# Prompt attention of one head group in strips of 32 queries against 64 keys per key tile

## The edit

The queries of a tile are rows 0 to 127, which stand for every fourth token. A strip of 32 of these rows needs, in each key tile, its own 32 rows and the 32 before them. The change scores the first group in strips: each strip of 32 queries meets 64 keys of each of the four key tiles, so 256 keys are kept instead of 512 and a unit has 512 columns instead of 768. In the probabilities and the mask, keys n and n+64 share a column. The score columns of strip 2 come in two products. The transposes go from six to four per head. For the value products the first group's values are kept in three layouts: `Vt` holds, for two key tiles at a time, rows 0 to 63 in one half and rows 64 to 127 in the other, and `Vw` holds rows 64 to 95 with 32 to 63, written by four GpSimd copies per pair of heads. The eviction of the values of the first group is split into four ScalarE instructions, and their store into two DMAs.

```diff
--- before.py
+++ after.py
@@ -79,7 +79,9 @@
 ROWS_G = 2 * 39
 YB_EARLY = 3
 UNITS = TILES
-KEYS_P = SEQ + 2 * P
+NEAR = 64
+KEYS_0 = TILES * NEAR
+KEYS_P = KEYS_0 + 2 * P
 KEYS_S = 2 * SEQ + P + GROUPS * NS
 ROT = 8
 LAST_ORDER = (TILES, 0, 1, 2, 3)
@@ -186,6 +188,8 @@
     Vt = r("Vt", [P, 2, TILES, GROUPS, P])
     Kst = r("Kst", [P, 2, TILES, P])
     Kns = r("Kns", [P, 2, P])
+    Vw = r("Vw", [P, 2, 2, P])
+    r.at += 4 * 2 * (SEQ - KEYS_0) * 2 + 2 * TILES * (SEQ - KEYS_0) - 4 * 4 * P
     vf = r("vf", [P, SEQ + P])
     pr = r("pr", [P, 2, KEYS_P])
     pT = r("pT", [P, 2, KEYS_P])
@@ -544,6 +548,8 @@
         if s != slot or not 0 <= c < AC or a >= TILES:
             return None
         return c * UNITS + a, c, a
+
+    NEAR_KEYS = ((0, 0, 0, NEAR), (1, 0, 0, NEAR), (2, 0, NEAR, 32), (3, 0, NEAR, NEAR), (2, 32, 32, 32))
 
     def quarters(src):
 
@@ -745,7 +751,7 @@
                         sp.wait_ge(qb_done, 3 * GROUPS * AC)
                         for k in range(2):
                             sp.wait_ge(k_out[k], 16 * (GROUPS * AC // 2))
-                            sp.wait_ge(v_out[k], 16 * GROUPS * (AC // 2))
+                            sp.wait_ge(v_out[k], 16 * (GROUPS + 1) * (AC // 2))
                     elif w >= 2:
                         user = kv_user(w)
                         if user is None:
@@ -1065,13 +1071,20 @@
                         pe.wait_ge(pt_dve, n)
                     if n >= 2:
                         pe.wait_ge(o_ev, n - 1)
-                    for g in range(GROUPS):
+                    for part, at, first_key, n_keys in NEAR_KEYS:
                         for h in range(2):
                             rows_h = slice(HD * h, HD * h + HD)
-                            out = score[h][:, 0:SEQ] if g == 0 else score[h][:, SEQ + P * (g - 1):SEQ + P * g]
-                            keys = slice(0, SEQ) if g == 0 else slice(P * a, P * a + P)
-                            mm = pe.matmul(out, qT[rows_h, c % 2, g, P * a:P * a + P], kT[rows_h, c % 2, g, keys],
-                                           start=True, stop=True)
+                            out = score[h][32 * part:32 * part + 32, 0:KEYS_0].rearrange("p (r n) -> p r n", n=NEAR)
+                            keys = kT[rows_h, c % 2, 0, 0:SEQ].rearrange("p (r n) -> p r n", n=P)
+                            pe.matmul(out[:, :, at:at + n_keys],
+                                      qT[rows_h, c % 2, 0, P * a + 32 * part:P * a + 32 * part + 32],
+                                      keys[:, :, first_key:first_key + n_keys], start=True, stop=True)
+                    for g in range(1, GROUPS):
+                        for h in range(2):
+                            rows_h = slice(HD * h, HD * h + HD)
+                            mm = pe.matmul(score[h][:, KEYS_0 + P * (g - 1):KEYS_0 + P * g],
+                                           qT[rows_h, c % 2, g, P * a:P * a + P],
+                                           kT[rows_h, c % 2, g, P * a:P * a + P], start=True, stop=True)
                     mm.then_inc(s_pe, 1)
                 u = unit_at(G - 1, 3)
                 if u:
@@ -1079,18 +1092,25 @@
                     pe.wait_ge(pt_act, n + 1)
                     pe.wait_ge(pt_dve, n + 1)
                     pe.wait_ge(vt_ev, GROUPS * (c + 1))
-                    for i in range(6):
-                        g, tile_ = (0, i) if i < TILES else (i - TILES + 1, a)
+                    for g in range(1, GROUPS):
                         for h in range(2):
-                            mm = pe.matmul(mixed_o[HD * h:HD * h + HD, :], Vt[:, c % 2, tile_, g, HD * h:HD * h + HD],
-                                           pT[:, h, P * i:P * i + P], start=(i == 0), stop=(i == 5))
+                            pe.matmul(mixed_o[HD * h:HD * h + HD, :], Vt[:, c % 2, a, g, HD * h:HD * h + HD],
+                                      pT[:, h, KEYS_0 + P * (g - 1):KEYS_0 + P * g], start=(g == 1), stop=False)
+                    pe.wait_ge(zrow_done, 4 * c + 6)
+                    for pair in range(2):
+                        for first, n_q, near in ((0, NEAR, Vt[:, c % 2, pair, 0]), (NEAR, 32, Vw[:, c % 2, pair]),
+                                                 (NEAR + 32, 32, Vt[:, c % 2, 2 + pair, 0])):
+                            for h in range(2):
+                                mm = pe.matmul(mixed_o[HD * h:HD * h + HD, first:first + n_q], near[:, HD * h:HD * h + HD],
+                                               pT[:, h, P * pair + first:P * pair + first + n_q],
+                                               start=False, stop=(pair == 1 and first > NEAR))
                     mm.then_inc(pv_pe, 1)
                 u = unit_at(G, 3)
                 if u:
                     n, c, a = u
                     pe.wait_ge(p_done, 2 * n + 2)
                     for h in range(2):
-                        for i in range(6):
+                        for i in range(KEYS_P // P):
                             mm = pe.transpose(score[h][:, P * i:P * i + P], pr[:, h, P * i:P * i + P], ident[:, :])
                         mm.then_inc(pt_pe, 1)
 
@@ -1604,9 +1624,17 @@
                         act.wait_ge(vt_pe, n + 1)
                         if c >= 2:
                             act.wait_ge(pv_pe, UNITS * (c - 1))
-                            act.wait_ge(v_out[c % 2], 16 * GROUPS * (c // 2))
-                        act.activation(Vt[:, c % 2, :, g, :], psum[:, BANK_KV, :].rearrange("p (a n) -> p a n", n=P),
-                                       ACT.Copy).then_inc(vt_ev, 1)
+                            act.wait_ge(v_out[c % 2], 16 * (GROUPS + 1) * (c // 2))
+                        if g == 0:
+                            for half in range(2):
+                                for r_ in range(2):
+                                    near = psum[NEAR * half:NEAR * half + NEAR, BANK_KV, :]
+                                    ins = act.activation(Vt[NEAR * r_:NEAR * r_ + NEAR, c % 2, 2 * half:2 * half + 2, 0, :],
+                                                         near.rearrange("p (a r n) -> p r a n", r=2, n=P)[:, r_], ACT.Copy)
+                            ins.then_inc(vt_ev, 1)
+                        else:
+                            act.activation(Vt[:, c % 2, :, g, :], psum[:, BANK_KV, :].rearrange("p (a n) -> p a n", n=P),
+                                           ACT.Copy).then_inc(vt_ev, 1)
                 u = unit_at(G, 3)
                 if u:
                     act.wait_ge(pt_pe, 2 * u[0] + 1)
@@ -2633,7 +2661,20 @@
                         pool.dma_start(kn_rows[g, :, P * c:P * c + P], Kns[P - NS:P, n % 2]).then_inc(new_out, 16)
                     else:
                         pool.wait_ge(vt_ev, n + 1)
-                        store(g, 1, c, Vt[:, c % 2, :, g, :], v_out[c % 2])
+                        if g == 0:
+                            pool.wait_ge(rot_done, rotated)
+                            for part in range(4):
+                                rows_ = slice(32 * part, 32 * part + 32)
+                                half = 2 * (part % 2 == 0)
+                                pool.tensor_copy(Vw[rows_, c % 2], Vt[rows_, c % 2, half:half + 2, 0, :])\
+                                    .then_inc(zrow_done, 1)
+                                pool.wait_ge(zrow_done, 4 * c + part + 3)
+                            dst = prompt_v[0][1][:, :, P * c:P * c + P].rearrange("n (p r) d -> n r p d", r=2)
+                            for r_ in range(2):
+                                pool.dma_start(dst[:, r_], Vt[NEAR * r_ + 32:NEAR * r_ + NEAR, c % 2, 2:4, 0, :])\
+                                    .then_inc(v_out[c % 2], 16)
+                        else:
+                            store(g, 1, c, Vt[:, c % 2, :, g, :], v_out[c % 2])
             pool.wait_ge(misc_ev, MISC_ALL)
             pool.wait_ge(prow_ev, 1)
             for n in range(3):
@@ -2743,15 +2784,22 @@
                 ropec[HD * h + s + i] = np.cos(ang[:, i])
                 ropes[HD * h + s + i] = sign * np.sin(ang[:, i])
     off = np.float32(-1.0e30)
-    maskp = np.full((P, TILES, KEYS_P), off, np.float32)
+    full = np.full((P, TILES, SEQ + 2 * P), off, np.float32)
     for a in range(TILES):
         tq = time[P * a:P * a + P][:, None]
         back = tq - time[None, :]
-        maskp[:, a, 0:SEQ][(back >= 0) & (back <= WINDOWS[0])] = 0
+        full[:, a, 0:SEQ][(back >= 0) & (back <= WINDOWS[0])] = 0
         back = tq - time[P * a:P * a + P][None, :]
         for g, dil in ((1, 4), (2, 16)):
-            view = maskp[:, a, SEQ + P * (g - 1):SEQ + P * g]
+            view = full[:, a, SEQ + P * (g - 1):SEQ + P * g]
             view[(back >= 0) & (back % dil == 0) & (back <= WINDOWS[g])] = 0
+    maskp = np.empty((P, TILES, KEYS_P), np.float32)
+    maskp[:, :, KEYS_0:] = full[:, :, SEQ:]
+    for n in range(4):
+        rows = slice(32 * n, 32 * n + 32)
```

(3 more changed lines are left out.)

## The program it belongs to

```python
DIL_GROUPS = ((128, 1), (512, 4), (2048, 16))   # (window, dilation), 8 heads of 64 each
def dilated_group_attn(q, k_rows, v_rows, q_rows, min_row, window, dilation):
    idx = q_rows[:, None] - dilation * jnp.arange(window // dilation + 1)[None, :]
    valid = idx >= min_row
    s = jnp.einsum('bqhd,bqjhd->bhqj', q, kg) * (HEAD_DIM ** -0.5)   # kg, vg: k and v at idx
    s = jnp.where(valid[None, None], s, -jnp.inf)
    lse = jax.nn.logsumexp(s, axis=-1)
    o = jnp.einsum('bhqj,bqjhd->bqhd', jnp.exp(s - lse[..., None]), vg)
    return o, lse
# the three groups' outputs are added with weights softmax(lse)
```

## The kernel as it stood

| | |
|---|---|
| time, median of 3 runs | 1114.38 us (1114.04 to 1115.67) |
| the profiled execution: time, span | 1115.68 us, 1113.8 us |
| TensorE products: busy | 1085.1 us, 97% of the span |
| VectorE, ScalarE, GpSimd: busy | 49%, 32%, 15% |
| first and last start of the units' scores | 101.2 and 391.4 us |
| granted TensorE clock, whole span | 0.998 |

### Its profile

The page is one execution under the profiler, slowest core; times in us unless marked ns, Lnnn a source line. Parts: engine busy times, 40 slices in busy tenths (PEclk is TensorE's granted clock), DMA queues, the critical chain, the costliest instruction groups (busy, mean ns, idle before and its releaser), DMA issues. The chain is left out here.

```text
span 1113.8 us, 28889 instructions
## 1 busy us (share of the span) xinstructions
PE 1085.1 (97%) x12093; PEld 936.1 (84%) x12093; DVE 550.8 (49%) x1226; ACT 361.5 (32%) x658; POOL 171.8 (15%) x242
## 2 busy tenths in 40 slices
PE   4899999999999999999999999999999999999997
PEld 3799999999999998898779999999966677777753
DVE  1845566565655654444445344434577333233326
ACT  5623333333333332332235444442241111111112
POOL 1334324233331200000000000000001112121111
PEclk9999999999999999999999999999999999999999
DMA  9969979989967737646989888629788999999997
GB/s 349 329 208 346 360 268 368 353 267 362 352 231 277 245 124 278 206 174 222 361 334 370 281 283 309 235 79 301 307 309 334 364 420 420 422 424 424 423 392 248
DMA packets 161816, 344.17 MB, mean 309 GB/s; under 512 B 11628, under 2 KB 116508, under 8 KB 147183
## 3 DMA queue, kind: packets, MB, share of 16 engines
q1 hardware_dynamic: 149086, 318.90, 77.7%
q0 software_dynamic: 5808, 16.05, 4.1%
q10 hardware_dynamic: 6832, 7.93, 2.1%
HBM read 322.08 MB, written 108.85 MB: 387 GB/s over the span
## 5 line engine op out<-in xcount | busy, mean ns | idle before, releaser
L1029 PE MATMUL psum<-hHi,whi 128*128 128x272 f32 x1200 | 353.6, 295 | 0.3 <-ACT rb L1644 0.3
L1029 PE MATMUL psum<-hLo,whi 128*128 128x272 f32 x1200 | 346.5, 289 | 0.0
L1029 PE MATMUL psum<-hHi,wlo 128*128 128x272 f32 x1200 | 345.3, 288 | 0.0
L1029 PEld LDWEIGHTS psum<-hHi,whi 128*128 128x128 f32 x1200 | 226.0, 188 | 11.2 <-issue 10.2
L1029 PEld LDWEIGHTS psum<-hHi,wlo 128*128 128x128 f32 x1200 | 226.2, 188 | 0.0
L1029 PEld LDWEIGHTS psum<-hLo,whi 128*128 128x128 f32 x1200 | 225.6, 188 | 0.0
L1818 DVE TENSOR_TENSOR wlo<-wraw,whi 128x1024 fp32r<-128x1024 f32 x100 | 133.6, 1337 | 73.5 <-ACT whi L1546 73.1
L1375 PE MATMUL psum<-e,xs 128*32 128x256 f32 x3072 | 169.2, 379 | 0.5 <-DVE xs L2442 0.4
L1375 PEld LDWEIGHTS psum<-e,xs 128*32 128x32 f32 x3072 | 115.2, 110 | 51.3 <-issue 2.2
L1546 ACT ACTIVATE whi<-wraw 128x1024 fp32r<-128x1024 f32 x100 | 105.0, 1051 | 24.6 <-PE psum L1029 22.9
L2655 POOL DMA_INDIRECT xg<-x_tok,piece x45 | 42.9, 953 | 433.2 <-DMA x_tok<-h 248.5
(11 more groups left out here) (390 smaller groups left out, 1556.8 us busy)
## 6 DMA issues: line engine op xcount, KB each, us to landing
e<-in_w_dram SPq DMA_DIRECT2D x96, 1024.0 KB, 14.9
wraw<-in_w_in_dram SPq DMA_DIRECT2D x76, 512.0 KB, 6.5
out_dram<-in_cache_k_dram SPq DMA_DIRECT2D x32, 1022.0 KB, 9.4
out_dram<-in_cache_v_dram SPq DMA_DIRECT2D x32, 1022.0 KB, 8.2
adar<-in_w_ada_dram SPq DMA_DIRECT2D x36, 512.0 KB, 7.4
kvr<-in_cache_k_dram SPq DMA_DIRECT2D x8, 2048.0 KB, 7.8
kvr<-in_cache_v_dram SPq DMA_DIRECT2D x8, 2048.0 KB, 10.4
out_dram<-in_cache_k_dram SPq DMA_DIRECT2D x8, 1016.0 KB, 9.1
```

Source lines behind the costliest of these rows:

```text
L1029: mm = pe.matmul(psum[:, t, 0:HALF], w[:, slot, k, :], x[:, k, cols], start=(k == 0 and n == 0), stop=(k == k_n - 1 and n == 2))
```

## On the chip

Run time went down by 1.3%.

The kernel takes 1100.99 us (median of 4 runs, 1100.16 to 1101.72) against 1114.21 us for the kernel before (median of 4): 13.2 us less. The ratio is 0.9871, with a 95% interval of 0.9857 to 0.9886. The range of the forecast began at 1103, and its likeliest case was a small loss.

A forecast was written before the change was run, and what follows sets the result against it. TensorE was taken as the bound; transposes -7.0, value products +7.8 and scores +1 gave about +1.6 us, a forecast of 1116 us, with a range of 1103 to 1121.

The forecast's parts named there:

- likeliest case: Whole kernel: slower, at a chance of 0.44, with about +1.6 us forecast.
- The bound: Stretch from 175 to 265 us: TensorE busy all 90 us, so shorter work on VectorE and ScalarE buys nothing.
- The transposes: Per attention unit: 12 passes fall to 8, about 0.44 us less, 7.0 us less over sixteen units.
- The value products: Per attention unit: 32 passes instead of 24, eight more at 61 ns, 0.49 us more, 7.8 us in all.
- a sign of this: Sample scores: passes with 32-wide weights took at most 36 ns for 128 columns, about 54 ns for 256.
- The scores: Per unit: eight passes at about 110 ns, 20 narrow at 30 to 55; 0 to 4 us more, say 1.
- The rival that was named: Value products paid by columns: 0.49 us less per unit; with transposes, 15 us less, 1099.5 us; faster: chance 0.36.

## Looking back

### Why the prediction was wrong

The main cause of the outcome is TensorE time per attention unit (a pair of heads and one query tile; there are sixteen). Over the sixteen units the changed kernel's trace has 4.2 us less for the scores, 3.2 us less for the value products and 7.0 us less for the transposes. That is 14.5 us from unrounded times; the medians differ by 13.2 us, and the ratio's interval allows 12.7 to 15.9. Putting the parts back one at a time cost 4.0 us for the scores, 1.9 us for the value products (not clear of noise by itself) and 6.6 us for the transposes, 12.5 us together.

**The bound: right.** The prediction said that TensorE alone sets the pace where the attention is woven into the projection, and that the shorter work on the other engines buys nothing. From 175 to 265 us TensorE is busy for all 90 us, before and after. With the shorter VectorE and ScalarE work alone, in the kernel before, the time did not move (ratio 0.9993, 0.9983 to 1.0003). The four extra GpSimd copies, and the values evicted in four pieces, show no wait of TensorE in the trace either; no run added them alone.

**The transposes: right.** Four fewer per unit were forecast at 7.0 us; with two per head put back the kernel took 6.6 us longer.

**The value products: wrong, and this is the step that failed.** The prediction priced a short pass by the width of its weights alone, 61 ns at 64 wide, so that 32 passes in place of 24 would cost 7.8 us more. They cost 3.2 us less by the trace, for the 24 short passes took 32 ns each, 0.77 us per unit. The 61 ns had been read off passes that stream 128 columns, where columns and width could not be told apart. The prediction's own numbers held a sign of this: at a width of 32 it had at most 36 ns for 128 columns and 54 ns for 256. With the same weights but 128 columns each, the 24 passes took 59 ns and the kernel 10 us more, so columns count. With the same columns but weights 128 wide, they took 112 ns and the kernel 32 us more, so width counts as well.

What joins the two is the order. The products of the two heads take turns, and their outputs lie in different halves of the 128 partitions. When all of one head came before all of the other, the very same passes took 54 ns each and the kernel 8.0 us more. A pass of 64-wide weights thus does have a price of its own, 54 to 56 ns, close to half of 112. The prediction missed that neighbours in different halves overlap, which nearly halves the time per pass: with the heads in turn, passes start in pairs, 5 to 8 ns apart, a pair every 56 ns. Its 61 ns was already such a half: those passes start in pairs as well, about 109 ns apart with their 128 columns. Whether it is the weight loads, the products or both that must overlap was not tried.

By the Trainium skill, "TensorE: Matmul & The Clock Gate", section "LDWEIGHTS (loading the stationary operand)", a weight load lasts as many nanoseconds as its columns divided by 1.2, which makes an estimate of 107 ns for 128 columns and 53 for 64. The spacing of the passes here, 112 and 54 ns, agrees; the records of single weight loads are longer, 191 and 138 ns, and overlap. The Trainium skill's "TensorEngine Tiling (Array Packing)", section "Key Properties", says that different tiles can load weights and multiply in parallel; the passes at 32 ns with the heads in turn, against 54 one after the other, agree.

**The scores: sign wrong, too.** The forecast was 0 to 4 us more; it is 4.2 us less by the trace and 4.0 by the run that put the old products back. The eight passes that stay were priced at 110 ns, near the 112 ns of 128-wide passes that contract 128 rows. They contract 64, the two heads in turn in different halves of the rows, and took 81 ns. Their records, too, start in pairs, but no run changed their order. The trace of the kernel before had them at 0.54 us, 68 ns each:

```profile
117.76 0.61 PE L1073 MATMUL psum<-kT,qT 64*128 64x128 f32 x8
118.30 1.53 PE L1085 MATMUL psum<-pT,Vt 128*64 128x128 f32 x24
```

The 20 narrow passes were at the low end of their range, 30 ns.

**The rival that was named** was nearer in its total, 1099.5 us, than the forecast. It charged a pass by its columns alone, taking 0.49 us per unit off the value products and nothing off the scores. The sum came out for reasons that the runs do not bear out in that form: the products fell by 0.20 us, the scores by 0.27. That these two misses cancel is luck.

### What to carry to other kernels

A price per pass taken from one shape need not hold for another: here 61 ns became 32. Before it is used for another, find rows that vary the columns, the width and the order of the passes separately. Cutting a product into narrow tiles was cheap on TensorE here so long as neighbours in the instruction order wrote different halves of the partitions: 32 ns a pass when two heads took turns, 54 when they did not. Where TensorE was busy without a gap, shorter work on VectorE and ScalarE was worth nothing (ratio 0.9993); only what TensorE executes changed the time.

### What the runs showed of the hardware

- Passes of fp32 products with weights of 128 rows by 64 columns, streaming 32 or 64 columns, came 32 ns apart on average when they went to the two partition halves in turn, 54 ns apart when all of one half came before all of the other, and 112 ns apart with weights 128 wide. With the halves in turn they start in pairs, 5 to 8 ns apart.
- Strips of 32 queries, with weights of 64 rows by 32 columns, ran at 30 ns a pass on average, with 256 columns in twelve passes of a unit and 128 in eight. A pass of 128 rows by 64 columns took 59 ns with 128 columns, so the narrow strips stream more columns in less time. Whether this needs strips that go to different quarters in turn was not tried.
- With 1039 passes in place of 865 in the same 90 us, the DMA engines' share was 0.99 in place of 0.94. The next saving in this stretch may meet them; no run here shows it.
